# Value products of eight cache samples: all eight value tiles on chip, key tile by key tile, four samples in turn

**Trace summary.** How to read it: one execution, slowest core, us unless ns; L and a number is a source line. 1 busy time by engine, 2 the same in 40 slices (tenths; PEclk the granted TensorE clock), 3 DMA queues, 4 the chain that set the end, 5 groups by cost and what they waited for, 6 DMA issues and landing times.

```text
span 2782.6 us, 52075 instructions
## 1 busy us (share of the span) xinstructions
PE 2727.3 (98%) x21592; PEld 2655.3 (95%) x21592; DVE 1253.7 (45%) x2081; ACT 736.8 (26%) x844; POOL 130.4 (5%) x311
## 2 busy tenths in 40 slices
PE   7999999999999999999999999999999999999996
PEld 6999999999999899999999999999999999999996
DVE  5444444443544532454545444444444444444445
ACT  4222222223232412332222222212121222122222
POOL 0000000000000011000000000000000000000003
PEclk9999999999999999999999999999999999999998
DMA  6566666664654289434444444344544354435432
GB/s 183 154 162 167 162 158 163 163 165 152 227 182 167 88 281 293 118 94 144 171 152 145 127 157 158 129 136 153 170 143 146 127 173 143 145 120 187 136 119 80
DMA packets 479506, 433.91 MB, mean 156 GB/s; under 512 B 18864, under 2 KB 445296, under 8 KB 475200
## 3 DMA queue, kind: packets, MB, share of 16 engines
q1 hardware_dynamic: 473296, 412.81, 48.4%
q0 software_dynamic: 6000, 18.00, 1.8%
HBM read 416.31 MB, written 148.40 MB: 203 GB/s over the span
## 4 chain that ended last, share of the span: by engine, by line
PE 94%; DVE 2%; DMA 1%; ACT 1%; issue 1%; SPq 0%; DVEq 0%; POOL 0%; ACTq 0%; POOLq 0%
PE bPB L492 7%; PE bPA L492 7%; PE bPB L494 7%; PE bPB L493 7%; PE bPA L494 7%; PE bPA L493 7%; PE bT L492 5%; PE bT L493 5%; PE bT L494 5%; PE bZ L646 3%; PE bSA L492 2%; PE bZ L494 2%; PE bSA L494 2%; PE bSA L493 2%; PE bSB L493 2%; PE bO L492 2%
## 5 line engine op out<-in xcount | busy, mean ns | idle before, releaser
L1079 DVE TENSOR_TENSOR w_low<-w_raw,w_high 128x2048 fp32r<-128x2048 f32 x196 | 448.8, 2290 | 209.2 <-ACT w_high L844 198.8
L844 ACT ACTIVATE w_high<-w_raw 128x2048 fp32r<-128x2048 f32 x195 | 371.7, 1906 | 425.4 <-PE bPB L494 425.3
L492 PE MATMUL bPA<-x_high,w_high 128*128 128x272 f32 x1376 | 407.3, 296 | 9.6 <-DVE x_low L1223 7.0
L492 PE MATMUL bPB<-x_high,w_high 128*128 128x272 f32 x1376 | 401.6, 292 | 0.0
L494 PE MATMUL bPA<-x_high,w_low 128*128 128x272 f32 x1376 | 397.5, 289 | 0.0
L493 PE MATMUL bPB<-x_low,w_high 128*128 128x272 f32 x1376 | 397.1, 289 | 0.0
L494 PE MATMUL bPB<-x_high,w_low 128*128 128x272 f32 x1376 | 396.5, 288 | 0.0
L493 PE MATMUL bPA<-x_low,w_high 128*128 128x272 f32 x1376 | 395.9, 288 | 0.0
L492 PEld LDWEIGHTS bPA<-x_high,w_high 128*128 128x128 f32 x1376 | 259.9, 189 | 14.4 <-DVE x_low L1223 7.4
L492 PEld LDWEIGHTS bPB<-x_high,w_high 128*128 128x128 f32 x1376 | 259.4, 189 | 7.2 <-issue 6.7
L493 PEld LDWEIGHTS bPA<-x_low,w_high 128*128 128x128 f32 x1376 | 260.0, 189 | 1.9 <-issue 1.9
(11 more groups left out here) (351 smaller groups left out, 6070.2 us busy)
## 6 DMA issues: line engine op xcount, KB each, us to landing
w_raw<-in_w_up SPq DMA_DIRECT2D x88, 1024.0 KB, 5.7
out_v_sample<-in_cache_swa_v SPq DMA_DIRECT2D x112, 584.0 KB, 6.6
out_k_sample<-in_cache_swa_k SPq DMA_DIRECT2D x112, 584.0 KB, 6.5
w_raw<-in_w_in SPq DMA_DIRECT2D x48, 1024.0 KB, 7.6
w_raw<-in_w_down SPq DMA_DIRECT2D x44, 1024.0 KB, 5.1
k_rows<-in_cache_swa_k SPq DMA_DIRECT2D x64, 256.0 KB, 3.5
v_cache_rows<-in_cache_swa_v SPq DMA_DIRECT2D x64, 256.0 KB, 4.5
w_raw<-in_w_out SPq DMA_DIRECT2D x16, 1024.0 KB, 9.1
```

Source lines behind the costliest of these rows:

```text
L492: pe.matmul(out, w_h, x_h, start=first, stop=False)
L844: act.activation(WH[c % 2][:, :], RAW[c % 2][:, :], ACT.Copy).then_inc(hi_done, 1)
L1079: dve.tensor_tensor(WL[c % 2][:, :], RAW[c % 2][:, :], WH[c % 2][:, :].bitcast(F32), ALU.subtract).then_inc(lo_done, 1)
```

**Starting point.**

| what | value |
|---|---|
| median of 3 runs | 2788.07 us (2787.91 to 2789.91) |
| the profiled execution's own time | 2784.15 us |
| its span, first to last instruction | 2782.6 us |
| TensorE busy (matmul) | 2727.3 us, 98% |
| VectorE, ScalarE, GpSimd busy | 1253.7, 736.8, 130.4 us |
| mean granted TensorE clock | 0.993 of full speed |
| moved by DMA | 433.91 MB, mean 156 GB/s |

**Task.**

```python
def dilated_branch_sample(q, k_all, v_all, window, dil, slopes):
    ...
    idx = w_rows + jnp.arange(tn)[:, None] - dil * steps[None, :]
    ...
    s = jnp.einsum('bqhd,bqkhd->bhqk', q, kg) * (SWA_HD ** -0.5)
    s = s - slopes[:, None, None] * (dil * steps).astype(F32)
    ...
    o = jnp.einsum('bhqk,bqkhd->bqhd', jnp.exp(s - lse[..., None]), vg)
    return o, lse.transpose(0, 2, 1)
```

**Modification.** Three things are changed together.

- The product loop: for each group of four samples (w = 0, 1), the eight tiles j are the outer loop and the four samples the inner one. Successive products write four different groups of 32 partitions in turn. The count of products is the same. TensorE waits once for all four samples' values (both parts) before each group, and tells of completion (`pvs_done`) twice per head, not 16 times. The two steps between the samples 3 and 4 move behind sample 7.
- Buffers: all eight samples have value tiles of their own. Value buffers 2 and 3 stay where the transposed prompt probabilities are, 4 lies over the prompt probabilities `probs`, 5 over the turned keys `k_t_high` and `k_t_low`, 6 and 7 over the two key buffers.
- SP's list: value 4 is loaded behind key 4, ahead of the second weight unit and key 5 (wait on `probs_turned`); 6 and 7 once the last two key tiles are turned, 5 once the scores are done (`qk_done`). The keys 0 and 1 of the next head wait for the end of this head's products.

```diff
--- before.py
+++ after.py
@@ -131,6 +131,7 @@
     o_att = o
     VN, o = place("v_rows", [P, 5, HD], F32, o)
     KNEW, o = place("k_new_rows", [SAMP, HD], F32, o)
+    o_sp = o
     SP_, o = place("probs", [P, 1280], F32, o)
     o_pt = o
     PT, o = place("probs_t", [P, 4, SEQ], F32, o)
@@ -152,12 +153,17 @@
     RM, o = place("row_of_sample", [SAMP, NB], F32, o)
 
 
-    KR, VR = [None, None], [None] * 4
+    KR, VR = [None, None], [None] * NB
     VR[2], r = place("v_cache_rows2", [P, 8, HD], F32, o_pt)
     VR[3], r = place("v_cache_rows3", [P, 8, HD], F32, r)
     assert r - o_pt <= 4 * SEQ * 4
+    VR[4], r = place("v_cache_rows4", [P, 8, HD], F32, o_sp)
+    assert r <= o_pt
+    VR[5], r = place("v_cache_rows5", [P, 8, HD], F32, o_kt)
+    assert r - o_kt <= 2 * (NKEY - SAMP) * 4
     r = o_hb
     for s in range(2):
+        VR[6 + s], _ = place(f"v_cache_rows{6 + s}", [P, 8, HD], F32, r)
         KR[s], r = place(f"k_rows{s}", [P, 8, HD], F32, r)
         VR[s], r = place(f"v_cache_rows{s}", [P, 8, HD], F32, r)
     WG, r = place("w_gate", [RANK, DK], F32, r)
@@ -234,7 +240,7 @@
     v_turned, v_rows_done = sem("v_turned"), sem("v_rows_done")
     scores_done, max_done, exp_done, norm_done = sem("scores_done"), sem("max_done"), sem("exp_done"), sem("norm_done")
     probs_turned, pt_done = sem("probs_turned"), sem("pt_done")
-    k_in, vnear_in, vfar_in = [sem("k_in0"), sem("k_in1")], [sem(f"vnear_in{i}") for i in range(4)], [sem(f"vfar_in{i}") for i in range(4)]
+    k_in, v_in = [sem("k_in0"), sem("k_in1")], [sem(f"v_in{b}") for b in range(NB)]
     rows_free, state_free = sem("rows_free"), sem("state_free")
     k_turned, kh_done, kl_done = sem("k_turned"), sem("kh_done"), sem("kl_done")
     qk_done, qp_done, qp_high = sem("qk_done"), sem("qp_done"), sem("qp_high")
@@ -355,19 +361,26 @@
 
             def k_rows(b):
                 n = 8 * hc + b - 1
-                if n > 0:
+                if b < 2 and hc:
+                    sp.wait_ge(pvs_done, at(2 * hc, it, 4))
+                elif b >= 2:
                     sp.wait_ge(k_turned, at(n, it, 16))
                 load_near("cache_swa_k", KR[b % 2], b, h, k_in[b % 2])
                 load_far("cache_swa_k", KR[b % 2], b, h, k_in[b % 2])
 
             def v_rows(b):
-                n = 16 * hc + 2 * (b - 4)
-                if b in (2, 3):
+                if b < 2 and hc:
+                    sp.wait_ge(pvs_done, at(2 * hc - 1, it, 4))
+                elif b in (2, 3):
                     sp.wait_ge(pv_done, at(hc + 1, it, 2))
-                for i, load in enumerate((load_near, load_far)):
-                    if n >= 0 and b not in (2, 3):
-                        sp.wait_ge(pvs_done, at(n + i + 1, it, 32))
-                    load("cache_swa_v", VR[b % 4], b, h, [vnear_in, vfar_in][i][b % 4])
+                elif b == 4:
+                    sp.wait_ge(probs_turned, at(hc + 1, it, 2))
+                elif b == 5:
+                    sp.wait_ge(qk_done, at(hc + 1, it, 2))
+                elif b >= 6:
+                    sp.wait_ge(k_turned, at(8 * hc + b + 1, it, 16))
+                load_near("cache_swa_v", VR[b], b, h, v_in[b])
+                load_far("cache_swa_v", VR[b], b, h, v_in[b])
             u = 3 * hc + 6
             for b in range(2):
                 k_rows(b)
@@ -376,12 +389,11 @@
             load_unit(w_cols(w_in, cols[0]), raw3, u, it, 6)
             for b in range(2, 5):
                 k_rows(b)
-                if b < 4:
-                    v_rows(b)
+                v_rows(b)
             load_unit(w_cols(w_in, cols[1]), raw3, u + 1, it, 6)
             for b in range(5, NB):
                 k_rows(b)
-            for b in range(4, NB):
+            for b in (6, 7, 5):
                 v_rows(b)
             load_unit(w_cols(w_in, cols[2]), raw3, u + 2, it, 6)
 
@@ -637,18 +649,16 @@
 
             pe.wait_ge(pts_done, n(3, 3))
             pe.wait_ge(pv_read, n(1, 1))
-            for b in range(NB):
-                out = BZ[b % 4 * SAMP:(b % 4 + 1) * SAMP, b // 4 * P:(b // 4 + 1) * P]
+            for w in range(2):
+                for b in range(4 * w, 4 * w + 4):
+                    pe.wait_ge(v_in[b], at(32 * (hc + 1), it, 64))
                 for j in range(8):
-                    if j % 4 == 0:
-                        pe.wait_ge([vnear_in, vfar_in][j // 4][b % 4], at(16 * (2 * hc + b // 4 + 1), it, 16 * 4))
                     rows = P if j < 4 else FAR
-                    ins = pe.matmul(out, PTS[0:rows, j, :], VR[b % 4][0:rows, j, :], start=j == 0, stop=j == 7, skip_group_check=True)
-                    if j % 4 == 3:
-                        ins.then_inc(pvs_done, 1)
-                if b == 3:
-                    part(u, 92, 94, it, 6)
-            part(u, 94, 96, it, 6)
+                    for b in range(4 * w, 4 * w + 4):
+                        out = BZ[b % 4 * SAMP:(b % 4 + 1) * SAMP, w * P:(w + 1) * P]
+                        ins = pe.matmul(out, PTS[0:rows, j, :], VR[b][0:rows, j, :], start=j == 0, stop=j == 7, skip_group_check=True)
+                ins.then_inc(pvs_done, 1)
+            part(u, 92, 96, it, 6)
 
             pe.matmul(BO[:, 0:SAMP], VN[0:SAMP, 4, :], PTS[0:SAMP, 8, :], start=True, stop=True)
             pe.wait_ge(ot_done, n(1, 1))
@@ -891,7 +901,7 @@
             act.wait_ge(smax_done, n(1, 1))
             act.activation(SS[:, :], SS[:, :], ACT.Exp, bias=SM[0:SAMP, 15:16], scale=1.0, accum_out=SM[0:SAMP, 16:17]).then_inc(sexp_done, 1)
             hi(u + 3, it, 6)
-            act.wait_ge(pvs_done, n(16, 16))
+            act.wait_ge(pvs_done, n(2, 2))
             act.activation(OT[:, :, :], BZ[:, 0:2 * P].rearrange("p (w d) -> p w d", w=2), ACT.Copy).then_inc(ot_done, 1)
         with act.Fori(0, HEADS // 2) as it:
             for hh in range(2):
```

**Estimate beforehand.** TensorE, busy 98% of the span, was taken as the bound. Savings of 67.8 and 1.0 less 8.4 us give 60.4 off 2784.15, 2723.7; with 3.9 to the median, 2728 us, range 2718 to 2758.

**Outcome.** The kernel now needs 1.6% less time.

The changed kernel takes 2742.55 us (median of 4 runs, 2739.65 to 2746.05) against 2788.44 us: ratio 0.9836, 95% interval 0.9823 to 0.9849. It is 46 us faster, where 60 were forecast. The profiled execution took 2742.92 us, 0.4 over the median here, while that of before, 2784.15, was 4.3 us under its own.

The account below looks back on a forecast made before the run.

Parts of the forecast that it names:

- part 1: Value products of four samples in turn: 0.109 us per four, 30.2 us in all against 98.0, 67.8 us saved.
- The tenth of a microsecond for the joint wait: Between a head's two groups of samples: 0.1 us guessed for the new joint wait, within the 3.78 us per head.
- rival B: Value products: the 32-column weight loads set the floor, 7.2 us a head, 27 us more in all, 2755 us; chance 0.18.
- C: Value products: the four in turn run one by one without overlap, 114 us against 98.0, 2812 us; chance 0.06.
- part 2: The two steps in the middle of the products move behind them: one interruption less per head, 1.0 us saved.
- part 3: SP's list: value 4 ahead of the second weight unit delays key 5, 1.2 us in seven heads, 8.4 us lost.
- rival D: Key loads: products as forecast, but keys 5, 6, 7 or value 5 slip, costing 24 us, 2743 us; chance 0.12.
- parts 4 to 6: Values 5, 6, 7 earlier, next head's keys 0 and 1 after the products, less cover at head end: cost 0.

Follow-up runs that it names:

- the fastest version: The changed kernel with the second weight unit (1 MB) moved from ahead of key 5 to behind key 7; 2713.04 us, ratio 0.9734.
- the case of pairs: Products two samples in turn instead of four, against the changed kernel with the second weight unit behind key 7; 2731.26 us, ratio 0.9797.

**Why the prediction was right, and where it was off.**

*The products* (part 1, 67.8 us): right, and nearly to the digit, 98.0 - 29.7 = 68.3 us. The reading of the earlier trace rows carried it: 0.109 us per four instead of per one, 3.71 us a head against 3.78. The tenth of a microsecond for the joint wait was not needed: the second group of samples starts 0.09 us after the first one's last instruction. The rule of the Trainium skill that spoke for rival B (TensorE: Matmul & The Clock Gate, Part 3: Packing small matmuls: weight loads overlap only when the row group differs) does not hold here: all loads use the same rows, and with a load for each of its four instructions a four still takes 0.109 us. Rivals B and C are out.

*The interruption* (part 2, 1.0 us): from the first to the last start of a head's products, together with the steps moved, the changed kernel gains 70.1 us over the stage: 102.9 - 27.5 = 75.4, less 8 x 0.66 for the later place of the two steps. Parts 1 and 2 foretold 68.8.

*Value 4 ahead of key 5* (part 3, 8.4 us): the place and the mechanism were right, the size was not. The runs show 27.3 us, more than its upper bound of 24. The later tile 5: 1.2 us in seven heads foretold, 2.29 in all eight measured, 18.3 us instead of 8.4. The prediction took 278 GB/s and a gap in the DMA engines' work that hides part of value 4; the runs with 0, 192 and 448 KB ahead show about 220 GB/s, and of a part hidden nothing shows. It counted SP's side as the two issues of value 4, not the slower issue of key 5 itself; whether that adds to the bytes or only shows them stays open. The clock behind the wait: not considered, 9.0 us. The term that was mis-sized is thus part 3, by 9.9 us in the late tile and by 9.0 in the clock. The wait of the key transposes' loads, 22.6 us, was foretold as about 14, over 25 in rival D. Rival D named the sum, 24 us, but for keys 6, 7 and value 5 slipping, and none of them did: tile 6 was late only through the clock, the products waited for no value. That the measured 2742.55 is D's 2743 is chance.

*Values 5, 6, 7, keys 0 and 1 of the next head, the shorter cover* (parts 4 to 6, all 0): right. ScalarE's wait ahead of its copy fell from 13.6 to 4.6 us:

```profile
ACT mixed_rows L905 <- PE bZ L659: 36.3, 8, 4.6
```

and the way from the last product to the first weight load of the next head's first key tile grew by the 0.66 us of the moved steps and by nothing else, 13.24 to 13.90.

The sum: 70.1 - 27.3 = 42.8 us, of which the profiled span shows 41.2; 1.6 us lie outside the stage. Of these 1.0 falls into the last 36 us of the trace, where the clock is at 0.50 from 21.8 us before the end instead of 18.3; in the fastest version it is 18.4 again, so this need not belong to the change. The rest was not traced to a cause. The forecast of 2728 missed by 14.5 us: 18.9 by part 3 and 1.6 outside, less 1.3 of products and less 4.7 since the profiled execution of before was 4.3 us under its median and that of the changed kernel 0.4 over.

**What to carry to other kernels.**

Independent small products with at most 32 stationary columns belong in turn into the four groups of 32 partitions, and the whole set of operands must be there first: the loop alone lost 36 us, the buffers and loads alone 16, both together gained 46. When buffers of one's own let transfers start earlier, look at what then stands behind them in the issuing queue: the load that already has no slack pays for every byte put ahead of it. And a wait of 2 to 3 us on the bounding engine is dearer than its length if the granted clock falls behind it; the move of one weight unit, worth 4 us before the change, was worth 29.5 after it.

**What the runs showed of the hardware.**

- TensorE in fp32, 32 stationary columns, 128 moving: 0.109 us per instruction in one partition group, and 0.109 us per four in four groups, the four starting 0.007 us apart. With eight instructions (loads and matmuls) per 0.109 us no limit of issue is seen.
- It starts instructions out of the order of its list: one for another group starts while three of the group ahead of it have still to start, six in the case of pairs.
- After 1.9 to 2.7 us without a matmul in dense work the granted clock fell to 0.50 for 3.41 us in six of eight heads, costing 1.5 us each; after waits near 10 us it was at 0.50 for 10 to 20 us. The length alone does not decide it: of the changed kernel's heads the two without a fall have 6.73 and 6.50 us from tile 4 to 5, others with a fall have 6.09 and 6.26. What decides was not settled. The number of falls may be why this kernel's runs spread by 6.4 us, those of the fastest version by 1.3: its slowest run has the lowest mean clock, 0.987 against 0.989 in the quickest. That was not tested further.
- An issue on SP, 0.55 us as a rule, took 2.4 to 3.8 us when 1.4 MB had been issued in the 1.9 to 2.6 us ahead of it, and what stood behind it in the list waited.
